# A hybrid RG-LRU and MLA encoder layer on 8 cores: cache loads in long runs, sample units of two key blocks, reordered set-up, FFN tiles that begin with sample and first pair

**Trace summary.** The page is one execution under the profiler, slowest core; times in us unless marked ns, Lnnn a source line. Parts: engine busy times, 40 slices in busy tenths (PEclk is TensorE's granted clock), DMA queues, the critical chain, the costliest instruction groups (busy, mean ns, idle before and its releaser), DMA issues.

```text
span 1811.4 us, 35269 instructions; the slowest of 8 cores (1788.8 to 1811.4 us)
## 1 busy us (share of the span) xinstructions
PE 1371.3 (76%) x11792; PEld 1004.6 (55%) x11792; DVE 600.3 (33%) x1291; ACT 858.8 (47%) x1886; POOL 234.4 (13%) x253
## 2 busy tenths in 40 slices
PE   0466556476688779878996998799889997999566
PEld 0154334355466557656774766576657664776354
DVE  2332111514524442452444244333432424122301
ACT  0245424324344454545465555655556565647211
POOL 2011210010030012002100300030003000310030
PEclk9987768578899889989999999999999998999798
DMA  8288988165244325423432443144323430333255
GB/s 205 70 70 113 128 115 120 40 195 206 95 165 159 128 76 174 156 94 126 164 129 88 140 159 125 59 150 143 114 70 135 144 105 36 131 119 105 72 185 174
DMA packets 110748, 225.72 MB, mean 125 GB/s; under 512 B 56944, under 2 KB 61680, under 8 KB 110064
## 3 DMA queue, kind: packets, MB, share of 16 engines
q1 hardware_dynamic: 73904, 199.16, 33.3%
q0 software_dynamic: 36672, 24.30, 10.7%
HBM read 235.99 MB, written 28.52 MB: 146 GB/s over the span
## 4 chain that ended last, share of the span: by engine, by line
PE 53%; DMA 14%; issue 11%; DVE 11%; ACT 9%; SPq 1%; DVEq 1%; ACTq 0%; POOL 0%; POOLq 0%
PE bank L730 13%; PE bank L748 9%; PE bank L649 5%; PE bank L650 4%; PE bank L665 4%; DMA wr<-wff_bf 4%; PE bankM L508 3%; PE bankM L574 3%; DMA krc<-ckr 3%; DMA V<-cckv 3%; DMA x<-xs_tok 2%; ACT rl L1005 2%; DMA stg_in<-w_in 2%; PE bankM L572 2%; DVE xc L1135 2%
## 5 line engine op out<-in xcount | busy, mean ns | idle before, releaser
L973 ACT ACTIVATE PT<-bank 128x512 bf16<-128x512 f32 (+1 forms) x640 | 346.8, 553 | 306.1 <-PE bank L650 237.8
L730 PE MATMUL bank<-xn2T,wr 128*128 128x256 bf16 (+1 forms) x2304 | 273.1, 275 | 50.4 <-ACT rl L1005 41.1
L748 PE MATMUL bank<-wr,hid 128*128 128x256 bf16 x2176 | 281.3, 275 | 34.3 <-DVE ff_sb L1362 14.9
L730 PEld LDWEIGHTS bank<-xn2T,wr 128*128 128x128 bf16 x2304 | 216.4, 101 | 89.6 <-issue 65.6
L665 PEld LDWEIGHTS bank<-V,PT 128*128 128x128 bf16 x2176 | 173.0, 101 | 149.5 <-issue 39.3
L649 PE MATMUL bank<-qlatT,KT 128*128 128x512 bf16 x544 | 213.8, 393 | 39.8 <-ACT PT L973 35.5
L748 PEld LDWEIGHTS bank<-wr,hid 128*128 128x128 bf16 x2176 | 204.8, 99 | 67.5 <-issue 42.6
L665 PE MATMUL bank<-V,PT 128*128 128x129 bf16 x2176 | 218.8, 226 | 20.6 <-DVE oln L1241 18.4
L650 PE MATMUL bank<-qrT,krT 128*128 128x512 bf16 x544 | 214.0, 393 | 0.0
L1447 POOL TENSOR_TENSOR hid<-rl 128x512 bf16<-128x512 f32 (+1 forms) x144 | 147.8, 1026 | 428.0 <-ACT rl L1005 427.9
L1005 ACT ACTIVATE rl<-bank 128x512 f32<-128x512 f32 (+1 forms) x144 | 82.6, 573 | 224.9 <-PE bank L730 224.9
(11 more groups left out here) (179 smaller groups left out, 1858.2 us busy)
## 6 DMA issues: line engine op xcount, KB each, us to landing
wr<-wff_bf SPq DMA_DIRECT2D x288, 512.0 KB, 3.8
x_in<-xp_all SPq DMA_DIRECT2D x33, 512.0 KB, 3.6
wff_bf<-w_ffn POOLq DMA_DIRECT2D x16, 1024.0 KB, 21.5
x<-xp_all SPq DMA_DIRECT2D x16, 512.0 KB, 4.5
y_own<-ff_sb SPq DMA_DIRECT2D x16, 512.0 KB, 2.9
stg_in<-w_in SPq DMA_DIRECT2D x8, 720.0 KB, 9.0
V<-cckv POOLq DMA_DIRECT2D x16, 256.0 KB, 13.2
ckv_p<-kv_f SPq DMA_DIRECT2D x33, 64.0 KB, 1.6
```

The lines of the kernel that those rows point to most:

```text
L730: ins = pe.matmul(bank[F][:, f2 * n:(f2 + 1) * n], t.wr[c % 3][:, ch, f2 * 128:(f2 + 1) * 128], t.xn2T[:, ch, 0:n], start=ch == 0, stop=ch ...
L748: ins = pe.matmul(bank[F][:, tt * 256:(tt + 1) * 256], t.hid[:, fc, tt * 128:(tt + 1) * 128], t.wr[c % 3][:, fc % 8, :], start=fc == 0 and ...
L973: act.activation(t.PT[u % 3][:, 0:n], src, AF.Exp, scale=ATTN_SCALE).then_inc(s["s_P"], 1)
```

**Timings so far.**

- median of 3 runs: 1816.8 us
- the profiled execution's own time: 1813.01 us
- its span on the slowest core (core 6): 1811.4 us, granted TensorE clock 0.916
- spans of the 8 cores: 1788.8 to 1811.4 us
- PE busy, share of span: 1371.3 us, 76%
- ACT / DVE / POOL busy: 858.8 / 600.3 / 234.4 us
- bytes moved: 225.72 MB in 110,748 packets, 56,944 of them under 512 B

**Reference program.**

```python
def trunk_layer(x, pos, ckv_past, krope_past, h0, conv0, lw):   # prompt: 4 x 4096 tokens; sample: 32 x 32 tokens, 4096 cached keys
    xn = rms_norm(x, g_pre_mix)
    proj = einsum('btd,dc->btc', xn, w_in)                 # 1024 -> 512 + 512 + 256 + 128 + 32
    x_lru, gate, c_q, c_kv, k_r = split(proj, ...)
    xc, conv_new = causal_conv(x_lru, conv0, conv_w, conv_b)
    h, h_last = rglru(xc, h0, w_a, b_a, w_i, b_i, lam)
    y_lru = h * gelu(gate)
    q = einsum('btr,rhe->bthe', rms_norm(c_q, g_q), w_uq)
    q_rope = apply_rope(q[..., 64:], cos, sin)
    ckv_new, krope_new = rms_norm(c_kv, g_kv), apply_rope(k_r, cos, sin)
    q_lat = einsum('bthn,rhn->bthr', q[..., :64], w_uk)
    o_lat = mla_prompt(...) if ckv_past is None else mla_attend(   # chunk-causal / all cached and new keys
        q_lat, q_rope, concat([ckv_past, ckv_new]), concat([krope_past, krope_new]), None)
    o_mla = einsum('bthr,rhv->bthv', o_lat, w_uv)
    x = x + rms_norm(einsum('btc,cd->btd', concat([y_lru, o_mla]), w_out), g_post_mix)
    hid = relu(einsum('btd,df->btf', rms_norm(x, g_pre_mlp), w_up))      # 1024 -> 4096
    x = x + rms_norm(einsum('btf,fd->btd', square(hid), w_down), g_post_mlp)
```

**Patch.** Cached keys are assigned to partitions in runs of eight consecutive keys, so that each partition's source is contiguous (the order of the keys does not matter to the softmax). A sample unit covers two key blocks: its exponential is 128x512 in place of two of 128x256. The set-up loads come in another order (identity, small vectors, `w_uq`, `w_ukv` and the sample's x ahead of W_in; the three wide gains last), and ScalarE alone evicts the transposes and the W_ql products. The 16 products of W_comb become a stream `c` inside the sample stage; `w_out` and the first cached keys load once W_in is cast. Eight of the 16 FFN casts stay in the sample stage (up weights), eight (down weights) go to stages 0 and 1. FFN tiles hold blocks 2k and 2k+1 counting the sample as block 0; the up half of a tile runs in an odd stage, its down half in the next; the down half of tile 7 runs beside the last mixing, and the last tile has 128 tokens.

```diff
+NSU = NB // 2 + 1
+SBASE = [NSU * _s for _s in range(5)]
+def sample_blocks(st, i):
+    return [quarter_place(4 * st + i // 4) + 2 * (i % 4) + e for e in range(2)] if i < NSU - 1 else [NB]
 def run_program(...):
     start()
     for tok, i in order(("as", 0, NA, 0.0, 0.24), ("ap", 0, NA, 0.215, 0.42), ("f", 0, len(SAMPLE_STEPS), 0.25, 1.0),
-                        ("bs", 0, NLRU, 0.27, 0.5), ("bp", 0, NLRU, 0.5, 0.72), ("a0", 0, NA, 0.44, 0.94)):
+                        ("bs", 0, NLRU, 0.27, 0.5), ("bp", 0, NLRU, 0.5, 0.72), ("a0", 0, NA, 0.44, 0.94),
+                        ("c", 0, NCOMB, 0.3, 0.8)):
...
-        if p == 1:
-            streams += [("w", 0, NUP, 0.0, 0.22), ("w", NUP, NDN, 0.22, 1.0)]
-        elif p > 1:
-            streams.append(("w", 0, NUP, 0.44, 1.0) if p % 2 == 0 else ("w", NUP, NDN, 0.0, 1.0))
+        if p:
+            streams.append(("w", 0, NUP, 0.44, 1.0) if p % 2 else ("w", NUP, NDN, 0.0, 1.0))
...
-    for i in range(NMIX):
-        mix(i, NOWN)
+    for tok, i in order(("m", 0, NMIX, 0.0, 0.9), ("w", NUP, NDN, 0.0, 1.0)):
+        mix(i, NOWN) if tok == "m" else ff(i, 7)
     for i in range(NUP + NDN):
         ff(i, 8)
 def tile_blocks(k):
-    return 2 if k else 1
+    return 2 if k < 8 else 1
# TensorE, fg_sample
-            pe.matmul(sc[:, 0:256], t.KT[:, ks], t.qlatT[0][:, :, toks], start=True, stop=False)
-            pe.matmul(sc[:, 0:256], t.krT[:, ks], t.qrT[0][:, :, toks], start=False, stop=True).then_inc(s["s_S"], 1)
+            for e, kb in enumerate(sample_blocks(st, i)):
+                ks = slice(kb * 128, (kb + 1) * 128)
+                pe.matmul(sc[:, e * 256:(e + 1) * 256], t.KT[:, ks], t.qlatT[0][:, :, toks], start=True, stop=False)
+                ins = pe.matmul(sc[:, e * 256:(e + 1) * 256], t.krT[:, ks], t.qrT[0][:, :, toks], start=False, stop=True)
+            ins.then_inc(s["s_S"], 1)
# TensorE, new stream of W_comb (evicted half by ScalarE, half by VectorE)
+    def comb(i):
+        if i < 16:
+            if i == 0:
+                pe.wait_ge(s["d_wout"], 32)
+            if i >= 2:
+                pe.wait_ge(s["s_prodc_dve"], i // 2) if i % 2 == 0 else pe.wait_ge(s["s_prodc_act"], 16 + i // 2)
+            pe.matmul(bank[(F, O0 + 2)[i % 2]][:, :], t.uvT[:, i // 2, :], t.wo_mla[:, i // 2, i % 2 * 512:(i % 2 + 1) * 512],
+                      start=True, stop=True).then_inc(s["s_prod"], 1)
# GpSimd, start
-        pool.dma_start(out=t.w_out_lru[:], ...); pool.dma_start(out=t.wo_mla[:], ...)
-        setup_over(pool, s)
-        for n in range(3):
-            cache_load(n)
+        pool.wait_ge(s["s_win"], 8)
+        cache_load(0)
+        cache_load(1)
+        pool.dma_start(out=t.wo_mla[:], ...).then_inc(s["d_wout"], 16)
+        cache_load(2)
+        pool.dma_start(out=t.w_out_lru[:], ...).then_inc(s["d_wout"], 16)
# GpSimd, cache_load
-        pool.dma_start(out=t.V[:, pl:pl + 8, 0:128], in_=t.cckv[st].rearrange("(b p) r -> p b r", p=128)[:, bs, :])
-        pool.dma_start(out=t.krc[:, n % 3, :, :], in_=t.ckr[st].rearrange("(b p) r -> p b r", p=128)[:, bs, :])
+        pool.dma_start(out=t.V[:, pl:pl + 8, 0:128], in_=t.cckv[st].rearrange("(q p b) r -> q p b r", q=4, p=128)[i])
+        pool.dma_start(out=t.krc[:, n % 3, :, :], in_=t.ckr[st].rearrange("(q p b) r -> q p b r", q=4, p=128)[i])
# GpSimd, casts: after every second quarter, and in front of pairs 1 and 2
+    def cast(n):
+        pool.dma_start(out=t.wff_bf[2 * n:2 * n + 2], in_=t.w_ffn[2 * n:2 * n + 2]).then_inc(s["d_wup" if n < 8 else "d_wdn"], 16)
     def front(k, q):
+        if q in (1, 2) and k % 5 == 2 and k < 20:
+            cast(4 * q + 4 + k // 5)
# SyncE, w_load: the first load of each half waits for its eight casts (before: all 16, ahead of stage 1)
+        if c == 0:
+            sp.wait_ge(s["d_wup"], 16 * 8)
+        if c == NUP:
+            sp.wait_ge(s["d_wdn"], 16 * 8)
# SyncE, start, new order
+        ident_f, vecs, gpm_sb, cbias; uq_f, ukv_f; x_load(0); stg_in c = 0..7 (c >= 2 waits for the cast of c - 2);
+        tab_load(0); gq, gkv; xl_s, st_h_sb; x_load(1), tab_load(1); gpostmix, gpremlp, gpostmlp
```

More of the change, by code:

```diff
@@ L30 @@
 NMIX = 14
+NCOMB = 17
 NUP = 16
 NDN = 35
-SBASE = [(NB + 1) * _s for _s in range(5)]
+NSU = NB // 2 + 1
+SBASE = [NSU * _s for _s in range(5)]
 UBASE = [SBASE[4]]
@@ L59, in sample_steps @@
     for st in range(4):
-        for i in range(NB + 1):
+        for i in range(NSU):
             out.append(("u", st, i))
-            n = 4 * st + i // 8 + 1
-            if i % 8 == 3 and n < 16:
+            n = 4 * st + i // 4 + 1
+            if i % 4 == 1 and n < 16:
                 out.append(("k", n // 4, n % 4))
-        out += [("d", st, NB + 1), ("d", st, NB + 2), ("n", st, 0), ("t", st, 0)]
+        out += [("d", st, NSU), ("d", st, NSU + 1), ("n", st, 0), ("t", st, 0)]
     return out
@@ L335, in declare @@
     print("sbuf left", sb_top - s1)
-    a_s = [s0, s1]
+    t.xl_s = nc.alloc_sbuf_tensor_at("xl_s", [128, 4, 4, 35], F32, offset=s1 - 3776)
+    t.krc = nc.alloc_sbuf_tensor_at("krc", [128, 3, 8, 32], BF16, offset=s1 - 1536)
+    a_s = [s0, s1 - 3776]
     t.stg_in = [sb(f"stg_in{i}", [128, NIN], F32, a_s) for i in range(2)]
@@ L462, in start @@
                 if n >= 2:
-                    pe.wait_ge(s["s_prodc_dve"], n // 2) if n % 2 == 0 else pe.wait_ge(s["s_prodc_act"], n // 2)
+                    pe.wait_ge(s["s_prodc_act"], n - 1)
                 pe.matmul(bank[4 + n % 2][:, 0:128], t.uqT[:, c, h, :], t.ukT[:, h, :], start=True, stop=True).then_inc(s["s_prod"], 1)
[L465 to L470, removed]
                 n += 1
@@ L660, in fg @@
                 pe.wait_ge(s["s_on"], p + 4)
+                if p == 0:
+                    pe.wait_ge(s["s_prodc_act"], 24)
             pe.wait_ge(s["s_P"], u + 1)
@@ L690, in fg_sample @@
                 pe.wait_ge(s["s_kt"], 1)
-            if i < NB and i % 8 == 0:
-                pe.wait_ge(s["s_ktc"], 4 * st + i // 8 + 1)
-                pe.wait_ge(s["s_krtc"], 4 * st + i // 8 + 1)
+            if i < NSU - 1 and i % 4 == 0:
+                pe.wait_ge(s["s_ktc"], 4 * st + i // 4 + 1)
+                pe.wait_ge(s["s_krtc"], 4 * st + i // 4 + 1)
             sc, _ = score_bank(SUSE["u", u])
-            pe.matmul(sc[:, 0:256], t.KT[:, ks], t.qlatT[0][:, :, toks], start=True, stop=False)
-            pe.matmul(sc[:, 0:256], t.krT[:, ks], t.qrT[0][:, :, toks], start=False, stop=True).then_inc(s["s_S"], 1)
+            for e, kb in enumerate(sample_blocks(st, i)):
[3 more added lines that the diff above has]
+            ins.then_inc(s["s_S"], 1)
         if tok in ("u", "d") and i >= 2:
@@ L703, in fg_sample @@
             pe.wait_ge(s["s_P"], u + 1)
-            for j in range(2):
-                ins = pe.matmul(bank[O0 + st % 2][:, j * 129:j * 129 + 129], t.PT[u % 3][:, j * 128:(j + 1) * 128],
-                                t.V[:, kb, 0:129], start=v == 0 and j == 0, stop=v == NB and j == 1)
+            for e, kb in enumerate(sample_blocks(st, v)):
+                for j in range(2):
+                    ins = pe.matmul(bank[O0 + st % 2][:, j * 129:j * 129 + 129], t.PT[u % 3][:, e * 256 + j * 128:e * 256 + (j + 1) * 128],
+                                    t.V[:, kb, 0:129], start=v == 0 and e == 0 and j == 0, stop=v == NSU - 1 and j == 1)
             ins.then_inc(s["s_PV"], 1)
@@ L721, in ff @@
             if i == 0:
-                pe.wait_ge(s["s_xn2T"], tile_first(k) + nb)
+                pe.wait_ge(s["s_xn2T"], 2 * k + nb)
                 if k:
                     pe.wait_ge(s["s_ffcp"], 4 * k)
+                else:
+                    pe.wait_ge(s["s_prodc_dve"], 8)
             else:
@@ L773, in start, with comb @@
         act.activation(t.lam_e[:], t.lam_e[:], AF.Ln, bias=t.onecol).then_inc(s["s_lam"], 1)
-        for i in range(16):
-            n = 2 * i + 1
+        for n in range(32):
             act.wait_ge(s["s_tr"], n + 1)
[L777 to L780, removed]
+            dst = t.uqT[:, n // 8, n % 8, :] if n < 16 else (t.ukT, t.uvT)[n % 2][:, (n - 16) // 2, :]
+            act.copy(dst, bank[6 + n % 2][0:64, 0:128]).then_inc(s["s_trc"], 1)
+        for n in range(16):
             act.wait_ge(s["s_prod"], n + 1)
[L782 to L786, removed]
+            act.copy(t.W_ql[:, n // 8, n % 8, :], bank[M[n % 2]][:, 0:128]).then_inc(s["s_prodc_act"], 1)
+    def comb(i):
+        if i > 0 and i % 2 == 0:
+            act.wait_ge(s["s_prod"], 16 + i)
+            act.copy(t.W_comb[:, i // 2 - 1, 512:1024], bank[3][:, :]).then_inc(s["s_prodc_act"], 1)
     def norm_sq(b):
@@ L1002, in ff @@
         if i < NUP:
+            if i == 0 and k == 0:
+                setup_over(act, s)
+                act.wait_ge(s["s_xcbf"], 2)
+                act.wait_ge(s["d_cs"], 16)
+                act.wait_ge(s["s_krtr"], 16)
             act.wait_ge(s["s_up"], 16 * k + i + 1)
@@ L1054, in start, with comb @@
```

(73 more changed lines are left out.)

59 lines of the change are left out of this document (25 added, 34 removed).

**Predicted.** The prediction took transfers and set-up order, not TensorE, to bound the first fifth of the span. Starting the first FFN stage 114 us earlier, with 15 us given back, gave 1816.8 - 114 + 15 = 1718 us, range 1672 to 1768.

**Effect.** Faster: a run takes 4.5% less time than it did.

The changed kernel ran in 1728.99, 1731.35, 1731.38 and 1744.68 us, on average 1734, against 1813.02 to 1819.83 us before (median 1816.2). In two more of its runs one die was slower at a lower clock (1785.7 and 1878.74 us), so the plain median of the first four, 1758.54 us, is no measure of the change. The ratio to the kernel before is 0.9547, 95% interval 0.9496 to 0.9599: 82 us less, 4.5%.

A forecast was written before the change was run, and what follows sets the result against it.

The forecast's parts named there:

- DMA engines 93% busy: In a 45 us stretch of the old sample stage, DMA engines 93% busy, TensorE 22.5 us, ScalarE 21.3 us, clock 0.76.
- The prediction's next step: In the sample stage, DMA load falls by perhaps 40%; TensorE and ScalarE with their handovers then bound it.
- the strongest way to the other side: Sample stage bound by fixed-order handovers; casts in stages 0 and 1 plus starved last tile outweigh set-up: about 1830 us; slower 0.03.
- Set-up: Before the sample stage: w_ukv fetched first, 16 of 64 small steps removed; first keys land by about 70 us, not 153.
- the place forecast for the first keys after the change: First cached keys, asked for near 45 us, should have landed by about 70 us in place of 153.
- The start near 45 us for the projections: In set-up, the sample's projections should begin when W_in is cast, near 45 us; DMA engines 22% busy leave room.
- Sample stage: The stretch from 153 to 364 us was put at about 180 us instead of 210, including the wait for x.
- The expected start of the first FFN stage: After the sample stage, the first FFN stage begins near 250 us, 114 us earlier.
- the smaller krc pieces: In the sample stage, 64 KB of krc, landing in 15.1 us in small pieces, becomes an eighth as many pieces.
- The 42 us wait for x: Between 153 and 364 us, a 42 us wait for x behind the casts, included in that stretch's saving.
- Given back: Losses of 15 us: eight casts in stages 0 and 1 about 7, last tile with 128 tokens about 8.
- both in one clause: At the end, the 128-token last tile waits for its weights and may lower the clock, about 8 us.

**Why the prediction was right, and which of its steps were not.**

The forecast was 1718 us (1672 to 1768), faster by over 0.5% with a chance of 0.95. It became 1734 us (1728.99 to 1744.68), 82 us less than before, where 99 were forecast.

**The main cause.** The sample stage of the kernel before was bound by its DMA transfers, and half of the FFN weights' casts left it. With all 16 casts put back into it and nothing else changed the kernel is 41 us slower, ratio 0.9774 against 0.9547, and the sample stage takes 193 us again, as before the change (190), and not 149. A cast, 1 MB written, takes DMA time wherever it is: 6.25 us of all sixteen engines in the trace before, 8.2 in the one after. In the sample stage it delays the cached keys, for which TensorE waited 55.7 us in all with 16 casts there and 14.3 with eight; in stages 0 and 1 it delays less. Whether the keys wait behind the casts in the one GpSimd queue or for the engines that they share is open: the casts were not tried on another queue. The second cause is the set-up: with the old one put back alone the kernel took 25 us more. With the short runs of keys alone it took about 10 us more, with units of one key block alone nothing more that can be measured. The four are 76 of the 82 us; each was measured with the others in place, so they need not add up exactly.

**What bounds the stage.** The prediction read DMA engines 93% busy, TensorE busy half the time, and took transfers for the bound. That held for the kernel before: TensorE waited 35.5 us for krc and 12.2 for V in this stage, against 15.8 for the exponentials. It also held for the parts that were moved: the casts, `w_out`, the short pieces. The prediction's next step failed: that the DMA load would fall by perhaps 40%, and TensorE and ScalarE with their handovers would then bind. The load fell from 165 to 143 us of all sixteen engines, about 14% (20% by the medians of the eight cores), for two reasons that it had no term for. `w_out` came in with 19 us, and a cast's packets took 3.9 us each where they had taken 3.1. The engines stayed 92% busy. The handovers are close behind, though: with units of one key block again the stage took 12 us more at 74% busy DMA engines. So the strongest way to the other side, a stage bound by its handovers and a kernel slower for the change (about 1830 us), did not come, but its bound is the one that stands next.

**Set-up: wrong in size.** The prediction let the first cached keys land at 153 us and so expected them 83 us earlier. It had taken the wait for krc that began at 135.10 for the first load. It was for the fifth load: the first score matmul ran at 113.6 us. The trace after has it at 64.4 us, 49 us earlier:

```profile
113.58 0.27 PE L695 MATMUL bank<-qlatT,KT 128*128 128x256 bf16 x1 [2.55 <-DVE KT L1334]
```

```profile
64.41 0.27 PE L704 MATMUL bank<-qlatT,KT 128*128 128x256 bf16 x1 [2.48 <-DVE KT L1346]
```

So the place forecast for the first keys after the change, about 70 us, was right, and the place read for them before it was 40 us too late. The start near 45 us for the projections and the reason given (`w_ukv` first, room in the DMA engines) were right: the first transposes of x came at 42.5 us.

**Set-up: not all of it reaches the end.** Of the 49 us, 21 are given back in the sample stage, 149 us against 128 with the old set-up put back. The loads of `w_out` used to run beside the loads of W_in and now share the DMA engines with the cached keys. The prediction had no term for that. The 16 products of W_comb are in the stage now, too; how much of the 21 us is theirs no run shows. It is not the 15.5 us stall of the first W_comb product: with the wait for the half of `w_out` that they don't read taken away the kernel was about 5 us faster, and TensorE's wait for cached keys grew by 14 us.

**Sample stage: wrong in size.** 30 us were expected from 153 us to the first FFN stage; sample stage and stage 0 together gave 44 us (191.7 to 154.5 and 60.1 to 52.9). The expected start of the first FFN stage 114 us earlier came out as 94 us: the first normalisation of an own block moved from 365.4 to 271.8 us. The prediction counted the smaller krc pieces among the chief reasons. The trace gives 64-byte pieces 27 ns each, 27.7 us of all sixteen engines in all, and the 512-byte pieces 93 ns each, 11.9 us in all. The Trainium skill (DMA: Bandwidth & Descriptors, Specifications) says that a transfer wants at least 512 B to run at line rate. The trace agrees in direction, 2.4 bytes per ns and engine at 64 B against 5.5 at 512 B. But 512 B was not the full rate here: the 4096-byte pieces of SyncE's queue, which are not cast, took 203 ns, 20 bytes per ns. The 16 us between the two sums became about 10 at the end.

**The 42 us wait for x: the cause right, the worth too high.** The prediction took it as caused by the casts. After the change this load lands in 6.6 us; with all casts in the sample stage it took 42.6 again. But 42 us is the time from its issue to its landing. In the kernel before, 23 of them lay in the sample stage, VectorE stood 5 us for it, and stage 0 became 7 us shorter without it. And a smaller one came in its place: with six of the down casts started in stage 0, the next x load took 24.4 us to land, and VectorE stood 6.4 us. The Trainium skill (DMA: Bandwidth & Descriptors, Queues, rings and completion order) says that an engine takes turns between queues, a packet at a time. The trace is in keeping with that, without showing the turns: this load is on another queue than the casts and was slow all the same.

**Given back: the sum nearly right, the parts not.** 15 us were expected, 7 for the casts in stages 0 and 1 and 8 in the tail. The tail alone gave back 16. But stages 1 to 15 became 4 us shorter, so 12 net were given back. The tiles explain both. With all casts in the sample stage, the new tiles and the old ones take the same time: 21 us in the tail against 17 in the stages ahead, 11 of them in stage 1. The casts were priced too low as well: with all of them in the sample stage, stage 1 took 82.5 us where it took 100.4, so they cost 18 us there, which the 11 us of the tiles hide. The tail is longer for two reasons. The down half of the tile ahead now runs in it, beside the last mixing: 54 us, where the mixing alone had taken 18. And the last tile, with half the tokens, took 80 us at a granted clock of 0.63, where the tile of 256 tokens had taken 99 us at 0.91. The windows show the last tile, first the changed kernel, then the one before:

```profile
1650.00:1730.00 80.00, 46.54 (x336) 35.70 (x336) 4.53 (x8) 7.51 (x23) 7.96 (x13) 0.63 0.60 199
```

```profile
1712.00:1811.00 99.00, 62.50 (x520) 49.66 (x520) 9.91 (x12) 14.15 (x35) 16.62 (x16) 0.91 0.51 165
```

The prediction had both in one clause, waiting for weights and a lower clock, and priced them at half. TensorE waited 18.8 us for weights in the tail where it had waited 2.5. By themselves the tiles are worth nothing here. By the order of steps they let the down weights' casts wait until stages 0 and 1, since the first down half moved from stage 1 to stage 2; that this makes them pay is argued and not shown, as a kernel with the old tiles and late casts was not tried.

So 20 us too much were expected of set-up and sample stage together, and 3 us too much to be given back: 1718 + 20 - 3 = 1735, against 1734, the measured ratio times the 1816.2 us of before. That the forecast came so near is in part luck: 83 us for the set-up were too many by 34, and 30 for the stage too few by 14.

**What to carry to other kernels.**

When the DMA engines are about as busy through a stage as here (86% before, 93% in the stretch that was read), list what they carry there that the stage itself does not need, and move that first: here moving eight casts (8 MB written) was worth more than longer runs and wider units together. Price a reordered set-up by what its loads will collide with where they go, and not by the start alone: 49 us earlier became 25. Look where a moved transfer really starts: the down casts were meant for two stages, and six of eight started in the first of them. And look for the first instruction of a stage in the timeline; the merged chain of waits leaves out short rows, and its first row for a tile need not be the first use.

**What the runs showed of the hardware.**

- In three kernels the granted clock of the sample stage was lower where TensorE stood idle for more of it: 0.77 with all casts in it (111 us busy of 195), 0.82 in the changed kernel (104 of 155), 0.92 with the old set-up (92 of 125). The first two ran the same 992 matmuls, in 111 and in 104 us. So part of what a transfer costs is paid again as slower matmuls.
- The granted clock also fell in the last tile, to 0.50 (the level of 1.2 GHz) from 1653 to 1690 us. 16 matmuls of 128 columns took 1.88 us there, nearly as long as 16 of 256 columns at the full clock in the tail before (1.92 us). Half the columns saved no time in them.
- One packet of a cast carried 32 KB and took 3.1 us on an engine before the change. The same packets took 4.1 us on average after it, and 4.6 in stage 0, where seven casts were started within 40 us. So a transfer's engine time is no fixed price.
